# A layer of attention, Mamba-2 and ConvFFN on eight cores: the squares of q and k on GpSimd, and block masks of two key tiles side by side

### What is the reference?

```python
# per sequence (16 of them, 2,048 positions, D_MODEL 1024, 8 heads of 128)
def rms_norm(x, g):
    return x * rsqrt(mean(x * x, axis=-1) + EPS) * g

def hybrid_token_mixer(h, ...):
    q, k, v, z, xbc, dt = split(h @ w_in)
    q = rms_norm(q.reshape(..., 8, 128), q_norm_g)      # one norm per head
    k = rms_norm(k.reshape(..., 8, 128), k_norm_g)
    y_attn = rms_norm(moba_attention(q, k, v), attn_norm_g)
    ...                                                 # conv, Mamba-2 scan, gate, norm
    return concatenate([y_attn, y_ssm], axis=-1) @ w_out

def moba_attention(q, k, v):
    # blocks of 256 keys; a query sees its own block (causal) and, of the blocks
    # that lie wholly before it, the 3 with the largest q . mean_block(k)
    gate = where(fully_past, q @ mean_block(k).T, -inf)
    sel = top_k(gate, 3)
    p = softmax(scale * (q @ k.T), over own block (causal) and sel)
    return p @ v

# layer: x = x + gate1 * hybrid_token_mixer(norm1(x)); x = x + gate2 * conv_ffn(norm2(x))
```

### What was edited?

Squares, masks and their constants.

ScalarE no longer squares the projected q and k from PSUM into bf16 (`sq`). VectorE copies the PSUM bank to SBUF in float32 (`raw`), and GpSimd multiplies `raw` with itself into `sq`. Ln and Exp on ScalarE now write and read `rs` in place, and `lnv` is gone. The mask matmul of an even key tile is put off until the odd tile's scores are made; then two matmuls of 32 rows each, one from rows 0 to 31 and one from rows 32 to 63, add the masks to the two banks. For that `nm2` holds the choice twice (rows 0 to 7 and 32 to 39), by one more copy of VectorE, and `eblk` has its entries of NEG = -30000 at both places. The "full" signal of an even masked tile comes with its mask matmul, so after the odd tile's scores.

```diff
--- before.py
+++ after.py
@@ -644,7 +644,7 @@
     xts = r.ring("xt", 8, [128, 1024])
     xn_a = r.ring("xn", 8, [128, 1024])
     wa = r.ring("wa", 2, [128, 8, 1024], BF16)
-    big_ones = r.one("big_ones", [128, 1024], BF16)
+    r = Room(r.off + 2 * KB)
     junk_a = r.one("junk", [128, 1024], BF16)
 
     r = Room(YR)
@@ -701,7 +701,7 @@
     wv = r.ring("wv", 2, [128, 8, 512], BF16)
     vtok = r.one("vtok", [128, 16, 8, 132], BF16)
     sq = r.ring("sq", 2, [128, 512], BF16)
-    lnv = r.ring("lnv", 2, [128, 512])
+    raw = r.ring("raw", 2, [128, 512])
     rs = r.ring("rs", 2, [128, 512])
     qT = r.ring("qT", 2, [128, S], BF16)
     kT0 = r.one("kT", [128, S], BF16)
@@ -754,7 +754,7 @@
     squared, rooted, xnormed, xn_used = sig("squared"), sig("rooted"), sig("xnormed"), sig("xn_used")
     zeroed = sig("zeroed")
     d_wq, d_wv = slots("d_wq", 2), slots("d_wv", 2)
-    q_sq, q_rs = sig("q_sq"), sig("q_rs")
+    q_raw, q_sq, q_rs = sig("q_raw"), sig("q_sq"), sig("q_rs")
     km_sum, km_done, gate_set, top_set, negm_set = (sig(n) for n in (
         "km_sum", "km_done", "gate_set", "top_set", "negm_set"))
     pt_sel, pt_used, den_rd = (sig(n) for n in ("pt_sel", "pt_used", "den_rd"))
@@ -982,11 +982,16 @@
                 masked = j >= 2 and blk <= own
                 i = e.mm(u.t[:, c0:512], kT[hb][:, kt * 128:(kt + 1) * 128], qT[hb][:, j * 512 + c0:(j + 1) * 512],
                          True, not masked)
-                if masked:
+                if not masked:
+                    i.then_inc(*u.filled)
+                elif kt % 2:
                     m0 = 256 if blk == own else 0
                     e.wait_ge(*PS.of("gate3", b, h, 1).out)
-                    i = e.mm(u.t[:, m0:512], eblk[:, blk, :], nm2[hb][:, (j - 2) * 512 + m0:(j - 1) * 512], False, True)
-                i.then_inc(*u.filled)
+                    for c in range(2):
+                        rows = slice(32 * c, 32 * c + 32)
+                        uc = PS.of("s1", b, h, j, kt - 1 + c)
+                        e.mm(uc.t[:, m0:512], eblk[rows, blk, :], nm2[hb][rows, (j - 2) * 512 + m0:(j - 1) * 512],
+                             False, True).then_inc(*uc.filled)
             elif kind == "p":
                 j, kt = s[2:]
                 d = kt - 4 * j
@@ -1230,25 +1235,16 @@
                     u = PS.of("v", b, tt, 0)
                     e.wait_ge(*u.full)
                     e.act(vtok[:, tt, 0:4, 0:128], u.t[:].rearrange("p (a c) -> p a c", a=4), AF.Copy).then_inc(*u.drained)
-            elif kind == "qa":
-                m, part = s[2:]
-                if part == 1:
-                    u = PS.of("qk1", b, h, m)
-                    e.wait_ge(*u.full)
-                    p = h * 8 + m - 2
-                    if p >= 0:
-                        e.wait_ge(*PS.of("qk2", b, p // 8, p % 8).full)
-                    e.act(sq[m % 2][:], u.t[:], AF.Square).then_inc(*q_sq.tick(b, h, m))
             elif kind == "qn":
                 m = s[2]
                 u = PS.of("qk2", b, h, m)
                 e.wait_ge(*u.full)
-                e.act(lnv[m % 2][:], u.t[:], AF.Ln, bias=epsT[:, 0:1]).then_inc(*u.drained)
-                e.wait_ge(*u.out)
                 p = h * 8 + m - 2
                 if p >= 0:
                     e.wait_ge(*PS.of("qk1", b, p // 8, p % 8).out)
-                e.act(rs[m % 2][:], lnv[m % 2][:], AF.Exp, scale=-0.5).then_inc(*q_rs.tick(b, h, m))
+                e.act(rs[m % 2][:], u.t[:], AF.Ln, bias=epsT[:, 0:1]).then_inc(*u.drained)
+                e.wait_ge(*u.out)
+                e.act(rs[m % 2][:], rs[m % 2][:], AF.Exp, scale=-0.5).then_inc(*q_rs.tick(b, h, m))
             elif kind == "s":
                 j, kt = s[2:]
                 c0 = max(0, kt - 4 * j) * 128
@@ -1499,6 +1495,15 @@
                     u = PS.of("v", b, tt, 1)
                     e.wait_ge(*u.full)
                     e.copy(vtok[:, tt, 4:8, 0:128], u.t[:].rearrange("p (a c) -> p a c", a=4)).then_inc(*u.drained)
+            elif kind == "qa":
+                m, part = s[2:]
+                if part == 1:
+                    u = PS.of("qk1", b, h, m)
+                    e.wait_ge(*u.full)
+                    p = h * 8 + m - 2
+                    if p >= 0:
+                        e.wait_ge(*q_sq.at(b, p // 8, p % 8))
+                    e.copy(raw[m % 2][:], u.t[:]).then_inc(*q_raw.tick(b, h, m))
             elif kind == "qn":
                 m = s[2]
                 g, ti = m // 2, m % 2
@@ -1538,7 +1543,8 @@
                         e.wait_ge(*PS.of("s1", b, h - 2, 3, 15).full)
                     else:
                         e.wait_ge(*zeroed.at("nm2", b))
-                    e.copy(nm2[hb][0:8, g2 * 512:(g2 + 1) * 512], u.t[0:8, :]).then_inc(*u.drained)
+                    e.copy(nm2[hb][0:8, g2 * 512:(g2 + 1) * 512], u.t[0:8, :])
+                    e.copy(nm2[hb][32:40, g2 * 512:(g2 + 1) * 512], u.t[0:8, :]).then_inc(*u.drained)
             elif kind == "p":
                 j, kt = s[2:]
                 if kt - 4 * j in (1, 3):
@@ -1618,7 +1624,7 @@
         e.memset(ones_f[:], 1.0)
         e.memset(ones_b[:], 1.0)
         e.memset(mean_b[:], 1.0 / 128)
-        e.memset(big_ones[:], 1.0)
+        e.memset(eblk[:], 0.0)
         e.memset(epsT[:], EPS)
         e.memset(oneT[:], 1.0)
         e.memset(mhalf[:], -0.5)
@@ -1627,10 +1633,10 @@
         e.wait_ge(*consts.at("gm"))
         e.select(ident_f[:], ones_f[:], [[-1, 128]], ALU.is_equal, zero, 0, 1)
         e.select(ident_b[:], ones_b[:], [[-1, 128]], ALU.is_equal, zero, 0, 1)
-        e.select(eblk[:].rearrange("p a b -> p (a b)"), big_ones[:], [[-1, 8], [0, 128]], ALU.is_equal, zero, 0, 1).then_inc(
-            *consts.tick("eb"))
+        ev = eblk[:].rearrange("p a b -> p (a b)")
+        e.select(ev, ev, [[-1, 8], [0, 128]], ALU.not_equal, big[0], 0, 1).then_inc(*consts.tick("eb"))
         e.wait_ge(*consts.at("eb"))
-        e.ts(eblk[:], eblk[:], NEG, None, ALU.mult)
+        e.select(ev, ev, [[-1, 8], [0, 128]], ALU.not_equal, big[0], -32, 1)
         e.select(tri_f[:], ones_f[:], [[1, 128]], ALU.is_ge, zero, 0, -1)
         e.select(ntri[:], ntri[:], [[0, 4], [1, 128]], ALU.is_ge, big[0], 0, -1)
         e.select(pastm[:], pastm[:], [[1, 8], [-2, 8]], ALU.is_ge, big[1], 6, 0).then_inc(*consts.tick("all"))
@@ -1777,6 +1783,14 @@
                     e.select(p[:, d * 128:(d + 1) * 128], p[:, d * 128:(d + 1) * 128], [[1, 128]], ALU.is_ge, zero, 0,
                              -1).then_inc(*pt_sel.tick(b, h, j, kt))
                 n += 1
+            elif kind == "qa":
+                m, part = s[2:]
+                if part == 1:
+                    e.wait_ge(*q_raw.at(b, h, m))
+                    p = h * 8 + m - 2
+                    if p >= 0:
+                        e.wait_ge(*PS.of("qk2", b, p // 8, p % 8).full)
+                    e.tt(sq[m % 2][:], raw[m % 2][:], raw[m % 2][:], ALU.mult).then_inc(*q_sq.tick(b, h, m))
             elif kind == "wq":
                 wq_issue(h)
             elif kind == "wu":
```

### What does the profiler show before the change?

How to read it: one execution, slowest core, us unless ns; L and a number is a source line. 1 busy time by engine, 2 the same in 40 slices (tenths; PEclk the granted TensorE clock), 3 DMA queues, 4 the chain that set the end, 5 groups by cost and what they waited for, 6 DMA issues and landing times.

```text
span 2889.8 us, 49635 instructions; the slowest of 8 cores (2878.0 to 2889.8 us)
## 1 busy us (share of the span) xinstructions
PE 2526.9 (87%) x14824; PEld 1284.1 (44%) x14824; DVE 1507.5 (52%) x2776; ACT 1517.6 (53%) x2934; POOL 1127.7 (39%) x1628
## 2 busy tenths in 40 slices
PE   2777778999989989999987677699999999899999
PEld 2333333555545534444443333345555554344444
DVE  1677772444433463755647777623444336455754
ACT  4555553687873442534527555438888535343532
POOL 5444452221125543555544544601111455444533
PEclk9888889999999999999998888899999999999999
DMA  7422224463222295957623222301001217865853
GB/s 185 77 41 38 34 28 61 138 119 46 67 67 71 61 170 109 167 121 149 139 67 66 41 34 38 50 28 45 16 16 24 81 59 119 152 116 107 143 108 68
DMA packets 86512, 236.00 MB, mean 82 GB/s; under 512 B 9728, under 2 KB 22144, under 8 KB 85744
## 3 DMA queue, kind: packets, MB, share of 16 engines
q0 software_dynamic: 60800, 158.42, 34.1%
q1 hardware_dynamic: 25456, 74.42, 7.6%
HBM read 369.83 MB, written 21.38 MB: 135 GB/s over the span
## 4 chain that ended last, share of the span: by engine, by line
PE 64%; DVE 10%; ACT 8%; issue 8%; DMA 6%; POOL 3%; POOLq 0%; DVEq 0%; ACTq 0%; SPq 0%
PE ps L114 56%; DMA wup<-w_up 4%; PE ps L117 4%; PE ps L121 3%; ACT agv L124 2%; DVE agv L139 1%; DVE acc L139 1%; DMA xt<-x 1%; DVE yv L127 1%; POOL actT L127 1%; DVE acc L127 1%; DVE xdt L127 1%; ACT acc L124 1%; ACT L124 1%; ACT PT L124 1%
## 5 line engine op out<-in xcount | busy, mean ns | idle before, releaser
L114 PE MATMUL ps<-hT,wup 128*128 128x512 bf16 x2816 | 631.7, 384 | 40.6 <-DMA wup<-w_up 40.6
L139 DVE SCALAR_TENSOR_TENSOR agv<-ps,pfm_sb,agv 128x511 f32<-128x511 f32 x704 | 482.1, 743 | 86.5 <-ACT agv L124 71.7
L114 PEld LDWEIGHTS ps<-hT,wup 128*128 128x128 bf16 x2816 | 276.5, 99 | 382.8 <-issue 68.1
L124 ACT ACTIVATE agv<-ps,pfm_sb 128x512 f32<-128x512 f32 x352 | 267.0, 776 | 232.3 <-POOL actT L127 133.1
L124 ACT ACTIVATE PT<-ps 128x512 bf16<-128x512 f32 (+3 forms) x640 | 317.4, 530 | 81.5 <-PE ps L114 69.0
L127 POOL TENSOR_TENSOR actT<-agv 128x512 bf16<-128x512 f32 x176 | 223.4, 1269 | 313.6 <-ACT agv L124 302.6
L114 PE MATMUL ps<-wdn,actT 128*128 128x512 bf16 x1408 | 309.3, 379 | 1.7 <-POOL actT L127 1.7
L158 POOL TENSOR_SCALAR_AFFINE_SELECT PT<-PT 128x128 bf16<-128x128 bf16 x256 | 73.1, 295 | 589.4 <-ACT PT L124 586.5
L127 POOL TENSOR_TENSOR x<-x,tb 128x512 f32<-128x512 f32 x128 | 162.4, 1269 | 321.9 <-DVE tb L127 321.9
L114 PE MATMUL ps<-hT,wqk 128*128 128x512 bf16 x1024 | 264.5, 382 | 17.1 <-POOLq L1984 17.1
L127 DVE TENSOR_TENSOR tb<-ps,gate_bc 128x512 f32<-128x512 f32 x128 | 88.5, 692 | 335.3 <-PE ps L114 335.3
(11 more groups left out here) (185 smaller groups left out, 3907.2 us busy)
## 6 DMA issues: line engine op xcount, KB each, us to landing
wup<-w_up POOLq DMA_DIRECT2D x176, 512.0 KB, 7.4
wx<-w_xbc POOLq DMA_DIRECT2D x96, 256.0 KB, 3.6
x<-x SPq DMA_DIRECT2D x48, 512.0 KB, 4.0
y<-x SPq DMA_DIRECT2D x32, 512.0 KB, 2.6
wdn<-w_down POOLq DMA_DIRECT2D x22, 512.0 KB, 13.8
xt<-x SPq DMA_DIRECT2D x16, 512.0 KB, 21.9
wqk<-w_qk POOLq DMA_DIRECT2D x16, 512.0 KB, 7.3
wap<-w_ada POOLq DMA_DIRECT2D x8, 1024.0 KB, 13.2
```

What stands on the lines that cost most here:

```text
L114: return NO_INST if self.h is None else self.h.matmul(out, lhsT=lhsT, rhs=rhs, start=start, stop=stop)
L124: return NO_INST if self.h is None else self.h.activation(out=out, in_=in_, func=func, **kw)
L139: return NO_INST if self.h is None else self.h.scalar_tensor_tensor(out=out, in0=in0, scalar=scalar, in1=in1, op0=op0, op1=op1)
```

### How fast was the old version?

| | |
|---|---|
| time, median of 3 runs | 2917.01 us (2909.58 to 3078.71) |
| profiled execution, span of the slowest core | 2889.8 us (cores 2878.0 to 2889.8) |
| TensorE busy (PE) | 2526.9 us, 87% |
| VectorE busy (DVE) | 1507.5 us, 52% |
| ScalarE busy (ACT) | 1517.6 us, 53% |
| GpSimd busy (POOL) | 1127.7 us, 39% |
| mean granted TensorE clock, both dies | 0.951 |

### What happened to the run time?

Slower: a run takes 7.9% more time than it did.

The changed kernel took 3203.6 us (median of 6 runs, 3122.13 to 3415.61; before 2920.06 us). Without the executions in which one die ran clearly longer at a lower clock, which that median contains, the ratio is 1.079 (95% interval 1.069 to 1.090): slower by about 230 us, where the 2980 us of the forecast meant about 67.

The account below looks back on a forecast made before the run. It took TensorE to bound the heads and summed +80 us for squares, +20 for the late signal, 18 off for masks and 10 for a freer ScalarE: 2913 + 72 = 2985 us. It predicted 2980 us, range 2900 to 3030.

Parts of the forecast that it names:

- TensorE is the bound in the heads, and what counts is whether it is kept fed: Heads: TensorE busy 115.18 of 120 us, ScalarE 97.98; all engines follow one list, so keeping TensorE fed decides.
- The square arrives after about 2.3 us, where the work in between offers 1.0 to 1.8 us: Projection to mean matmul: copy, GpSimd's square and signals take about 2.3 us; slots offer 1.0 to 1.1 or 1.5 to 1.8.
- +80 for this half: Moved squares: TensorE's added standing, 5.7 us per head, for 7 heads in 2 sequences, +80 us.
- 10 off for a freer ScalarE: ScalarE loses one square of 0.597 us for each of 128 projections; 10 us off the total.
- gross term: Before mean matmuls: TensorE would stand 4 x 1.2 + 4 x 0.6 = 7.2 us per head.
- The deduction of 1.5 us per head: Heads: some 1.5 us that TensorE stands already, taken off 7.2 us per head, leaving 5.7.
- 18 us off for the two masks at once: Mask matmuls as overlapping pairs: up to 38 us over 16 heads, about half counted, 18 us off in the sum.
- 20 us on for the late signal of the even tile: Late signal of even masked tiles adds bank waits where a mean takes the third bank: +20 us.
- three bank waits of 0.5 us per head: Bank ring in the heads: a mean taking the third bank waits three times 0.5 us per head.
- The high end, 3030 us: Whole kernel: upper end of the predicted range 2900 to 3030 us.
- the sum of 2985: Whole kernel: 2913 + 72 = 2985 us, from all terms together.
- The way to the other side: Rival: ScalarE's exps lengthen slots so squares pass within them, and masks overlap fully: about 2880 us; faster given 0.10.

### Why the direction was right and the size was wrong

**What slowed the kernel.** The heads are bound by TensorE, and the change made TensorE wait in two ways that add up: for the squares, which now go over VectorE and GpSimd (120 us when only the squares were moved), and for the masks in pairs (107 us when only the masks were changed), together 227 of the about 230 us; the forecast had 67. The heads account for 225 of core 2's 229 us.

**TensorE is the bound in the heads, and what counts is whether it is kept fed: right.** In the heads of the first sequence ScalarE, the second engine, had 30 us less to do (265.18 to 235.16 us busy) and the stretch still grew by 113.9 us. In 120 us of the heads TensorE's busy time fell from 115.18 to 89.33.

**The square arrives after about 2.3 us, where the work in between offers 1.0 to 1.8 us: right in mechanism, short in its sum.** With only the squares moved, in the projection looked at, the mean matmul came 2.51 us after the last projection matmul had been streamed: 0.43 to VectorE's start, copy 0.68, step 0.22, GpSimd 1.03, step 0.15. The forecast had GpSimd slower (1.27) and the steps between engines shorter, and came out 0.2 us below. That the wait is the price of the squares is shown by the kernel with the whole change in which each mean matmul reads the square of the projection before: it took 3004 us, as with only the masks changed (3007 us), so the 98 us of extra work on VectorE and 130 on GpSimd cost nothing on balance. The sum gave +80 for this half with 10 off for a freer ScalarE, so 70 in place of 120. Its gross term was 7.2 us per head, 50 us per sequence; by the starts of the matmuls it was 64 us (54.7 shown as idle). The deduction of 1.5 us per head "that it stands now", 10.5 us per sequence, was about twice too large: in the trace of before the means stand 5.6 us by starts (2.3 shown as idle). Of the 10 us for a freer ScalarE nothing is seen in TensorE's waits for ScalarE's exp before scores (7.4 us before, 7.0 with only the squares moved).

**18 us off for the two masks at once, 20 us on for the late signal of the even tile: this is the step that failed.** It gave +2 us; with only the masks changed it was +107. Two terms were mis-sized.

- The late signal cost 73 us and not 20: with the same masks as full-array matmuls, put off behind the odd tile's scores, the kernel took 2973 us against 2900. The forecast counted three bank waits of 0.5 us per head. In the trace the waits released by ScalarE's exp rise from 15 to 69 in a sequence, about eight more per head and about 0.7 us each by starts. With three banks in the ring, the third user after an even tile takes that tile's bank, whose exp has just been let start, and that user is now a mean, now a score: the means wait 14.1 us for the exp in a sequence (1.3 before) and the scores 18.2 (7.4 before). With a fourth bank in the ring these waits vanish and the price of the late signal is 36 us, the rest before the products with the values; but that kernel, with one output bank fewer, waits there already, and this rest was not taken apart.
- The 32-row form gave nothing back and cost 34 us on top (3007 against 2973 us), 16 in the heads of the first sequence. The matmuls do overlap, both done in 0.39 us. But the array stood about 0.1 us before the pair and 0.1 after: score, pair and next matmul take 0.31 + 0.32 = 0.63 us, where three full-array matmuls take 0.65. So a pair over 512 queries saves 0.02 us; one over 256 takes 0.09 us more than its two full-array matmuls (0.47 against 0.38 us with the score). The loss lies elsewhere. Each head has four casts of the choice, of 0.67 us each, on VectorE and not two, and TensorE waits for them before scores, 14 times and 9.6 us in a sequence (0 before), which with the hidden tail of about 0.17 us each is 12 of the 16 us. The even tile's signal also comes 0.1 us later than with full-array masks, and the means stand 2.4 us more. This is read from the traces; no run has the doubled casts without the 32-row form. The Trainium skill, "TensorEngine Tiling (Array Packing)", section Tiling Modes, says that changing the tiling mode drains TensorE; the trace agrees, with the 0.1 us on each side of a pair.

**The bounds.** The high end, 3030 us, left 45 us above the sum of 2985; the masks alone missed their term by 105. The way to the other side had two parts. That longer slots would hide the square did not happen: 56 of 56 means waited for it. That the masks would overlap fully did happen (0.39 us for two), and paid nothing.

**The clock** took a part that the forecast left out. The granted clock of the heads was 0.98 before and with only the masks changed, 0.96 with only the squares moved and 0.93 with both. After a stand of 2.04 us four projection matmuls took 1.91 us (1.2 GHz) where they take 1.03. With both halves the same 1088 products with the values were busy 121.9 us in the first sequence where it was 115.0, and a projection matmul took 398 ns on average where it was 379. By these rows the lower clock may hold some 15 of the 113.9 us, an estimate, since durations contain the pipeline. No run changed the clock by itself.

### What carries over to other kernels?

Where one list orders all engines and TensorE is the bound, price a moved operation by the time from its input's last matmul to the matmul that needs it, hops between engines included, and set that against the time of the matmuls that stand between. Here VectorE and GpSimd were busy for 51% and 40% of the time, and TensorE waited for them all the same. A signal that is put off is paid at the ring of buffers: count which use takes the same bank next, over every kind of use that shares the ring. And when small matmuls are packed side by side in between full-array ones, count the stand at both changes of shape and the copies that lay the operand out twice before any gain from the overlap.

### What did the runs show of the hardware?

- A pair of 32-row matmuls over 512 columns in different row groups ran in 0.39 us, as long as one, but with about 0.1 us of stand on either side between full-array matmuls. That the two overlap is what the Trainium skill, "TensorE: Matmul & The Clock Gate", Part 3, says.
- GpSimd multiplied a 128x512 float32 tile with itself into bf16 in 1.04 us, where its product of two different float32 operands of this size took 1.27 us. From VectorE's end to GpSimd's start there were 0.21 to 0.22 us.
- Idle time of TensorE in the profile leaves out about 0.17 us per wait (the modelled tail of the matmul before): over the 56 waits for the squares, with only these moved, TensorE stood 64 us by the starts of its matmuls, and 54.7 were shown.
